# Probabilities times values in three fp32r passes, three chunks behind the scores, with the modulation sums taken early

## The diff under test

The probabilities are written twice, once rounded to fp32r and once in f32; VectorE forms the rest of the two. The values are split in the same way, the rest by GpSimd. TensorE takes three fp32r passes, and a chunk's values now stand three chunks behind its scores. The modulation sums become single rows ([1, 512]), summed around the last latent tile ahead of attention, copied back by ScalarE, stored to DRAM and broadcast to 128 partitions by DMA in the last heads; VectorE finishes them in SBUF. The load of w_o is issued two chunks later.

```diff
+        p_lo = [parts_at(f"p_lo{i}", "reg_work", 3 * S + i * 512, [P, 512]) for i in range(4)]
+        p_hi = [parts_at(f"p_hi{i}", "reg_mod", 2 * D + i * 512, [P, 512]) for i in range(4)]
+        v_hi = [parts_at(f"v_hi{i}", "reg_work", at0, [P, T, VH + 1]) for i, at0 in enumerate((6144, 10432))]
+        v_lo = [parts_at(f"v_lo{i}", "reg_mod", 4 * D + i * T * VH, [P, T, VH]) for i in range(2)]
...
+            sp.wait_ge(rows_taken, 8)
+            sp.dma_start(mod_rows, acc[0:1, 2 * D:]).then_inc(rows_stored, 16)
...
             def values(h, hp, c):
...
-                pe.wait_ge(exp_done, h * CHUNKS + (c + 1))
+                pe.wait_ge(p_rest, h * CHUNKS + (c + 1))
...
-                mm(PS[0:VH + 1, 6 + half, q0 - half * 512:q0 - half * 512 + w], v_h[hp][:, j, :], probs[c % 4][:, 0:w],
-                   j == 0, c in (3, CHUNKS - 1)).then_inc(pv_done, 1)
+                at = slice(q0 - half * 512, q0 - half * 512 + w)
+                mm(PS[0:VH + 1, 6 + half, at], v_hi[hp][:, j, :], p_hi[c % 4][:, 0:w], j == 0, False)
+                mm(PS[0:VH, 6 + half, at], v_lo[hp][:, j, :], p_hi[c % 4][:, 0:w], False, False)
+                mm(PS[0:VH + 1, 6 + half, at], v_hi[hp][:, j, :], p_lo[c % 4][:, 0:w], False,
+                   c in (3, CHUNKS - 1)).then_inc(pv_done, 1)
...
-                mm(PS[:, m % 2, :], ones[:], acc[:, sec * D + half * 512:sec * D + half * 512 + 512], True, True).then_inc(bc_done, 1)
+                mm(PS[0:1, m % 2, :], ones[:, 0:1], acc[:, 2 * D + m * 512:2 * D + m * 512 + 512], True, True).then_inc(rows_summed, 1)
...
-                    if not nxt and 4 <= c < 8:
-                        mod_row(c - 4)
-                    if c >= 2:
-                        values(h, hp, c - 2)
+                    if c >= 3:
+                        values(h, hp, c - 3)
                     elif not first:
-                        values(h - 1, np_, CHUNKS - 2 + c)
+                        values(h - 1, np_, CHUNKS - 3 + c)
...
+            for m in range(4):
+                mod_row(m)
             zn_tile(T - 1)
+            for m in range(4, 8):
+                mod_row(m)
...
+            def row_taken(m):
+                act.wait_ge(rows_summed, m + 1)
+                nc.scalar.activation(acc[0:1, 2 * D + m * 512:2 * D + m * 512 + 512], PS[0:1, m % 2, :], ACT.Copy).then_inc(rows_taken, 1)
...
+                nc.scalar.activation(p_hi[c % 4][:, 0:w], PS[:, s_bank(c), 0:w], ACT.Exp)
                 nc.scalar.activation(probs[c % 4][:, 0:w], PS[:, s_bank(c), 0:w], ACT.Exp).then_inc(exp_done, 1)
...
-                        if c == 6 and isinstance(h, int) and h == H - 2:
-                            act.wait_ge(vh_out, H)
+                        if c == 3 and isinstance(h, int) and h == H - 2:
+                            act.wait_ge(qp_done, 2 * H)
+                            act.wait_ge(rows_stored, 16)
+                            for dst, src in ((Ga, ln_g[0, 0:1, :]), (Ba, ln_b[0, 0:1, :]), (A2, mod_rows[:, 2 * D:3 * D]),
+                                             (B2, mod_rows[:, D:2 * D]), (g1p, mod_rows[:, 0:D])):
+                                act.dma_start(dst, src.broadcast_to([P, D])).then_inc(ld_ln, 16)
+                        if c == 8 and isinstance(h, int) and h == H - 2:
+                            act.wait_ge(v_rest, H)
                             act.dma_start(wo_sb, w_o[0].rearrange("(k p) n -> p k n", p=P)).then_inc(ld_wo, 16)
...
-                    if c == 2 and not first:
+                    if c == 3 and not first:
                         o_copy(h - 1, 1)
-                    if c == 6:
+                    if c == 7:
                         o_copy(h, 0)
...
+            def p_part(h, c):
+
+                w = chunk(c)[3]
+                dve.wait_ge(exp_done, h * CHUNKS + (c + 1))
+                dve_.tensor_tensor(p_lo[c % 4][:, 0:w], probs[c % 4][:, 0:w], p_hi[c % 4][:, 0:w].bitcast(F32),
+                                   ALU.subtract).then_inc(p_rest, 1)
...
                 for c in range(CHUNKS):
+                    if c < 5 or not nxt:
+                        p_part(h, c)
                     if nxt and c < 2:
                         rope(n, np_, c, c)
...
+                    if nxt and c >= 5:
+                        p_part(h, c)
+                    if not nxt:
+                        modulation(c)
...
+            def v_parts(n, np_):
+                pool.wait_ge(vh_out, n + 1)
+                g_.tensor_tensor(v_lo[np_][:], V_all[:, :, bass.ds(n, 1), :].rearrange("p t o d -> p t (o d)"),
+                                 v_hi[np_][:, :, 0:VH].bitcast(F32), ALU.subtract).then_inc(v_rest, 1)
```

More of the change, by code:

```diff
@@ L63, in build_trunk @@
     y_rows = nc.dram_tensor("y_rows", [TOPK * S, D], F32, kind="Internal").ap()
+    mod_rows = nc.dram_tensor("mod_rows", [1, 4 * D], F32, kind="Internal").ap()
     inv_rows = nc.dram_tensor("inv_rows", [2, 512], F32, kind="Internal").ap()
@@ L154, in build_trunk @@
         probs = [reg_work[:, 3 * S + i * 512:3 * S + (i + 1) * 512] for i in range(4)]
-        v_h = [reg_work[:, at0:at0 + T * (VH + 1)].rearrange("p (t d) -> p t d", t=T) for at0 in (6144, 10432)]
+        p_lo = [parts_at(f"p_lo{i}", "reg_work", 3 * S + i * 512, [P, 512]) for i in range(4)]
+        p_hi = [parts_at(f"p_hi{i}", "reg_mod", 2 * D + i * 512, [P, 512]) for i in range(4)]
+        v_hi = [parts_at(f"v_hi{i}", "reg_work", at0, [P, T, VH + 1]) for i, at0 in enumerate((6144, 10432))]
+        v_lo = [parts_at(f"v_lo{i}", "reg_mod", 4 * D + i * T * VH, [P, T, VH]) for i in range(2)]
         o_un = reg_work[:, 7168:8192].rearrange("p (a q) -> p a q", a=2)
@@ L296, in build_trunk @@
         c_ready = sem("c_ready")
-        ld_win = sem("ld_win")
+        ld_win_wv = sem("ld_win_wv")
         ld_wk = sem("ld_wk")
-        ld_wv = sem("ld_wv")
         ld_wo = sem("ld_wo")
@@ L314, in build_trunk @@
         krot_done = sem("krot_done")
-        krT_done = sem("krT_done")
+        turned_rope = sem("turned_rope")
         krT_out = sem("krT_out")
@@ L328, in build_trunk @@
         zlo_out = sem("zlo_out")
-        tab_turned = sem("tab_turned")
         tab_out = sem("tab_out")
@@ L345, in build_trunk @@
         exp_done = sem("exp_done")
+        p_rest = sem("p_rest")
+        v_rest = sem("v_rest")
         pv_done = sem("pv_done")
@@ L356, in build_trunk @@
         on_out = sem("on_out")
-        bc_done = sem("bc_done")
-        bc_out = sem("bc_out")
+        rows_summed = sem("rows_summed")
+        rows_taken = sem("rows_taken")
+        rows_stored = sem("rows_stored")
         ld_ln = sem("ld_ln")
-        ld_ln2 = sem("ld_ln2")
         ld_xs = [sem(f"ld_xs{i}") for i in range(2)]
@@ L450, in _ @@
                 sp.dma_start(pos_i[:], positions.rearrange("o (t p) -> p (o t)", p=P)).then_inc(ld_pos, 16)
-            sp.dma_start(win_sb, w_in[0].rearrange("(k p) n -> p k n", p=P)).then_inc(ld_win, 16)
+            sp.dma_start(win_sb, w_in[0].rearrange("(k p) n -> p k n", p=P)).then_inc(ld_win_wv, 16)
             sp.dma_start(x_tok[:, 4:8, :], x_t[:, 4:8, :]).then_inc(ld_x[1], 16)
@@ L481, in _ @@
             for k in range(2):
-                sp.dma_start(wv_raw[:, k, :].rearrange("p (h n) -> p h n", h=H), ukv[:, k, :, NOPE:]).then_inc(ld_wv, 16)
+                sp.dma_start(wv_raw[:, k, :].rearrange("p (h n) -> p h n", h=H), ukv[:, k, :, NOPE:]).then_inc(ld_win_wv, 16)
             load_wq(0)
@@ L527, in _ @@
             head(H - 3, False, False, True, False, 6)
-            sp.wait_ge(qp_done, 2 * H)
-            sp.dma_start(Ga, ln_g[0, 0:1, :].broadcast_to([P, D])).then_inc(ld_ln, 16)
-            sp.dma_start(Ba, ln_b[0, 0:1, :].broadcast_to([P, D])).then_inc(ld_ln, 16)
             head(H - 2, False, True, False, False, 7)
@@ L588, in _ @@
                     load_down(E - 1)
-            sp.dma_start(lng2, ln_g[0, 1:2, :].broadcast_to([P, D])).then_inc(ld_ln2, 16)
-            sp.dma_start(lnb2, ln_b[0, 1:2, :].broadcast_to([P, D])).then_inc(ld_ln2, 16)
+            sp.dma_start(lng2, ln_g[0, 1:2, :].broadcast_to([P, D])).then_inc(ld_ln, 16)
+            sp.dma_start(lnb2, ln_b[0, 1:2, :].broadcast_to([P, D])).then_inc(ld_ln, 16)
             sp.wait_ge(y_all, 1)
@@ L629, in _ @@
                 xT_group(g)
-            pe.wait_ge(ld_win, 16)
+            pe.wait_ge(ld_win_wv, 16)
             pe.wait_ge(xT_out, KD)
@@ L754, in values @@
                 half, j, q0, w, diag = chunk(c)
-                pe.wait_ge(exp_done, h * CHUNKS + (c + 1))
+                pe.wait_ge(p_rest, h * CHUNKS + (c + 1))
                 if c == 0:
-                    pe.wait_ge(vh_out, h + 1)
+                    pe.wait_ge(v_rest, h + 1)
                 if c in (0, 4) and not (isinstance(h, int) and h == 0):
                     pe.wait_ge(un_out, h * 2 - (1 - half))
-                mm(PS[0:VH + 1, 6 + half, q0 - half * 512:q0 - half * 512 + w], v_h[hp][:, j, :], probs[c % 4][:, 0:w],
```

(85 more changed lines are left out.)

## The computation

```python
mod = (silu(c) @ w_mod + b_mod)[:, None, :]
sh1, sc1, g1, sh2, sc2, g2 = jnp.split(mod, 6, axis=-1)
h = x * (1.0 + sc1) + sh1
# attention, for each of 16 heads; q and k have 64 + 32 elements, v has 64
s = (q_nope @ k_nope.T + q_rope @ k_rope.T) * scale
s = jnp.where(key_pos[None, :] <= q_pos[:, None], s, -jnp.inf)
p = jax.nn.softmax(s, axis=-1)
o = p @ v
y = o @ w_o
x = layer_norm(ALPHA * x + (1.0 + g1) * y, ln_g[0], ln_b[0])
h = x * (1.0 + sc2) + sh2
x = layer_norm(ALPHA * x + (1.0 + g2) * moe(h), ln_g[1], ln_b[1])
```

## Baseline

| what | us |
|---|---|
| median of 3 runs | 1136.7 |
| the profiled execution's own time | 1137.55 |
| its span in the trace | 1135.8 |
| TensorE busy | 1037.4 (91%) |
| VectorE busy | 738.4 (65%) |
| ScalarE busy | 434.8 (38%) |
| GpSimd busy | 334.7 (29%) |
| chain that ended last: TensorE's share | 81% |
| TensorE / VectorE / ScalarE / GpSimd busy in 425 to 448 us | 22.59 / 13.46 / 9.71 / 7.99 |

### Its profile

The page is one execution under the profiler, slowest core; times in us unless marked ns, Lnnn a source line. Parts: engine busy times, 40 slices in busy tenths (PEclk is TensorE's granted clock), DMA queues, the critical chain, the costliest instruction groups (busy, mean ns, idle before and its releaser), DMA issues.

```text
span 1135.8 us, 15430 instructions
## 1 busy us (share of the span) xinstructions
PE 1037.4 (91%) x4558; PEld 712.5 (63%) x4559; DVE 738.4 (65%) x1001; ACT 434.8 (38%) x693; POOL 334.7 (29%) x305
## 2 busy tenths in 40 slices
PE   0999799999999999999899983799999999999976
PEld 0755576666666666665478872577777777777632
DVE  8279554555454555555478888777777777777636
ACT  0342434344333344433521102445555545555402
POOL 1000213242222323222324432233333333333226
PEclk9999899999999999999899995799999999999999
DMA  9977001111111211115222236589989785699565
GB/s 345 333 270 240 7 1 19 28 17 21 21 21 17 33 21 17 26 17 169 55 66 75 75 130 242 216 325 342 351 342 353 295 319 199 247 341 359 176 239 219
DMA packets 100453, 187.12 MB, mean 165 GB/s; under 512 B 70210, under 2 KB 70210, under 8 KB 85058
## 3 DMA queue, kind: packets, MB, share of 16 engines
q1 hardware_dynamic: 88724, 165.71, 42.3%
q0 software_dynamic: 10656, 16.80, 4.3%
q10 hardware_dynamic: 1040, 4.19, 1.1%
HBM read 181.21 MB, written 27.33 MB: 184 GB/s over the span
## 4 chain that ended last, share of the span: by engine, by line
PE 81%; DVE 9%; DMA 4%; issue 3%; ACT 2%; POOL 1%; SPq 0%; DVEq 0%; ACTq 0%; POOLq 0%
PE banks L610 75%; PE banks L921 3%; DVE kT_lo L1357 1%; DMA reg_work<-reg_work 1%; DVE reg_mod L1276 1%; PE banks L620 1%; DMA reg_up<-in_w_mod_dram 1%; PE banks L938 1%; DMA reg_x<-y_rows 1%; PE banks L868 1%; DMA reg_mod<-in_b_mod_dram 1%; DVE reg_h L1378 0%; PE banks L652 0%; DVE reg_up L1360 0%; DMA reg_work<-h_rows,idx_u 0%
## 5 line engine op out<-in xcount | busy, mean ns | idle before, releaser
L1664 DVE TENSOR_TENSOR wgu_lo<-gu_ring,wgu_hi 128x2048 fp32r<-128x2048 f32 x72 | 164.5, 2286 | 90.7 <-ACT wgu_hi L1217 89.4
L1217 ACT ACTIVATE wgu_hi<-gu_ring 128x2048 fp32r x70 | 134.0, 1915 | 131.7 <-PE banks L610 128.0
L1080 ACT ACTIVATE reg_work<-banks 128x512 f32<-128x512 f32 x192 | 93.4, 489 | 231.4 <-PE banks L610 231.0
L610 PE MATMUL banks<-reg_work 128*65 128x512 f32 (+3 forms) x384 | 155.8, 488 | 0.0
L1367 DVE TENSOR_REDUCE nm<-banks 128x1 fp32r<-128x128 f32 (+7 forms) x128 | 96.1, 756 | 80.8 <-PE banks L610 79.2
L610 PE MATMUL banks<-reg_x,reg_work 128*128 x288 | 129.6, 593 | 1.7 <-DVE reg_work L1675 1.7
L610 PE MATMUL banks<-qT_hi,kT_hi 97*128 97x512 f32 x192 | 121.4, 632 | 6.2 <-DMA qT_hi<-nm 4.7
L610 PE MATMUL banks<-wgu_hi,xgT_hi 128*128 128x512 f32 x288 | 116.9, 406 | 2.8 <-DVE xgT_lo L1654 2.8
L610 PE MATMUL banks<-wgu_hi,xgT_lo 128*128 128x512 f32 x288 | 113.7, 395 | 0.0
L610 PE MATMUL banks<-wgu_lo,xgT_hi 128*128 128x512 f32 x288 | 112.9, 392 | 0.0
L610 PEld LDWEIGHTS banks<-reg_x,reg_work 128*128 128x128 f32 x288 | 52.0, 190 | 53.6 <-issue 53.6
(11 more groups left out here) (303 smaller groups left out, 2053.7 us busy)
## 6 DMA issues: line engine op xcount, KB each, us to landing
gu_ring<-in_w_gate_dram SPq DMA_DIRECT2D x32, 1024.0 KB, 6.3
gu_ring<-in_w_up_dram SPq DMA_DIRECT2D x32, 1024.0 KB, 9.3
reg_x<-in_w_down_dram SPq DMA_DIRECT2D x32, 1024.0 KB, 8.0
reg_up<-in_w_mod_dram SPq DMA_DIRECT2D x16, 1024.0 KB, 6.6
reg_x<-in_x_dram SPq DMA_DIRECT2D x2, 2048.0 KB, 14.5
reg_klo<-in_w_mod_dram SPq DMA_DIRECT2D x4, 1024.0 KB, 5.9
reg_work<-in_w_mod_dram SPq DMA_DIRECT2D x4, 1024.0 KB, 5.3
reg_work<-inv_rows SPq DMA_DIRECT2D x32, 128.0 KB, 3.8
```

The source lines that it names most:

```text
L610: return nc.tensor.matmul(o, a, b, start=start, stop=stop, skip_group_check=True)
L1080: nc.scalar.activation(probs[c % 4][:, 0:w], PS[:, s_bank(c), 0:w], ACT.Exp).then_inc(exp_done, 1)
L1217: nc.scalar.activation(wgu_hi[half][:], raw[:, :, half * 4:half * 4 + 4, :], ACT.Copy).then_inc(gu_hi, 1)
L1664: dve_.tensor_tensor(wgu_lo[half][:], raw[:, :, half * 4:half * 4 + 4, :], wgu_hi[half][:].bitcast(F32), ALU.subtract).then_inc(gu_lo, 1)
```

## Measured

The edit cost 4.6% of the run time.

The changed kernel took 1187.33 us (median of 4 runs, 1185.02 to 1197.39) against 1137.41 us: the ratio is 1.0461, 95% interval 1.0408 to 1.0514. The forecast was 1132 us with a range up to 1145. The profiled execution happens to be the longest of the four (1197.39 us, span 1195.6), so the trace is of an execution some 10 us longer than the median.

The account below looks back on a forecast made before the run. TensorE was taken to bound the attention stretch. From 1136.7 us: -5 (heads), -4 (modulation sums leaving the end), +2 (sums ahead of attention), +2 (end) gave 1131.7; predicted 1132 us, between 1121 and 1145.

Parts of the forecast that it names:

- Three fp32r passes are cheaper than full f32: Probabilities-values product, 512 columns: three passes 0.70 us against about 0.87; saves about 1.3 us a head, some 20 over sixteen.
- TensorE bounds the heads: Attention stretch: TensorE is the bound, so the time follows its queue there; heads net about 5 us faster in all.
- The second exponential finds room on ScalarE: Heads: ScalarE takes each exponential twice, 5.8 us more in a head of 23 us, yet keeps room on average.
- I put 0.6 us more there: Added TensorE wait per head at the next head's rough scores, behind three subtractions and two doubled exponentials; 0.50 us before.
- the contended case: Three of twelve subtractions slowed beside GpSimd: 1.5 us more wait a head, heads lose 9 us, 1146 us; slower overall 0.27.
- The two chains: Per head, ScalarE's doubled exponentials and VectorE's subtractions: 0.6 us at the rough scores, some 0.4 from chunk 8 on.
- worth about 4 us: End of attention: modulation sums leave the last head, 8 products of 0.87 us; gain about 4 us, ScalarE becoming the limit.
- cost 2 us: Ahead of attention: the modulation sums placed there add 2 us.
- The wait for the row of maxima, forecast to move into the last head with no sum: Later load of output weights eases the wait of 3.82 us but moves part into the last head; counted as 0.

## Looking back

### Why the prediction was wrong

The kernel became 50 us slower (1137.41 to 1187.33 us) where 5 us of gain were forecast. The main cause is VectorE's subtraction of rounded from full probabilities, twelve in each head: with them alone taken out and TensorE's passes kept, the kernel took 1138.61 us, 48.7 less. They stand in VectorE's queue, in part stretched by GpSimd's work beside them, and hold back the row maxima of the next head, without which TensorE cannot go on with that head's rough scores (the products from which the maxima are taken).

The whole splits by two of the runs. The early modulation alone took 1147.96 us. Adding the three passes, the second exponential and the split of the values, without the subtractions, gave 1138.61 us, 9.4 less. Adding the subtractions gave 1187.33.

- **Three fp32r passes are cheaper than full f32: right, the size too large. TensorE bounds the heads: true only without the subtractions.** The estimate was 1.3 us a head; its own terms (0.17 us for 512 columns, scaled by width, nothing at 128) add up to 1.4. With the subtractions out, two heads took 47.4 us instead of 49.3, so 0.95 us a head, some 15 us in all instead of 20. A 512-column product takes 0.74 us, not 0.70, where it took 0.87. Only 9.4 us of the 15 reached the time: beside the kernel with the early modulation alone, the row of maxima was waited for 7.63 us instead of 4.31 around the last head, and one row maximum 6.46 instead of 2.46.

- **The second exponential finds room on ScalarE: right as far as TensorE goes.** Without the subtractions ScalarE is busy 27.9 us in two heads of 47.4 us, and TensorE's clock is full, with no regular wait for ScalarE. Where the subtractions stay and GpSimd's query rests are cut short, VectorE waits 0.34 us for the second exponential ahead of the first row maximum; what that costs was not tried.

- **"I put 0.6 us more there": this is the step that failed.** The forecast saw that the rough scores already wait for VectorE and that three subtractions would stand ahead of the first row maximum. It priced them at uncontended durations and held the contended case, three of twelve at 1.7 us and 1146 us in all, to be the less likely one. The two chains together were put at 0.6 + 0.4 = 1.0 us a head. Measured, the subtractions cost 48.7 us, 3.0 us a head on average over sixteen, and even the unlikely case was 41 us short. Two heads take 54.6 us instead of 49.3. The 192 subtractions were busy 155.4 us; at the durations that they have beside an idle GpSimd (0.68, 0.55, 0.38 and 0.27 us for 512, 384, 256 and 128 columns, 96, 32, 32 and 32 of them) they would be busy 65.3 + 17.6 + 12.2 + 8.6 = 103.7 us. In the trace stretched ones (1.40 and 1.34 us in head 12, for 256 and 128 columns) stand between the rotation of the queries and the first row maximum, while GpSimd adds and splits the next head's queries. With those splits cut from 512 to 32 columns the kernel took 1159.33 us, 28.0 less, what the clock gave back and what the freed key rests gave included. So the overlap with GpSimd is a large part of the loss; how much of the subtractions' own price it is stays open.

- The kernel before gave the warning in one row: a key rest of 64x512 took 1.72 us where another operation of that size took 0.68. Such a stretch is not a property of that instruction but of the place; whatever stands there pays it. With three subtractions moved behind the row maxima, both key rests took the long time (3.45 us together where they took 1.78 and 0.67), and the kernel stayed at 1193.07 us.

- In the trace a 256-column subtraction started at 505.71, while a GpSimd addition ran from 505.04 to 506.82, and ended at 507.11, 0.29 us behind that addition, though it takes 0.38 alone. The Trainium skill, page "SBUF — State Buffer", section "SBUF: two separate sides", says that VectorE and GpSimd share a pair of ports as an exclusive lock: a VectorE operation with two inputs in SBUF and a GpSimd operation that reads SBUF do not share it, but the later one blocks until the first is done. By that rule the trace agrees: the end follows GpSimd's end, not the number of columns.

- **TensorE's clock was left out of the forecast.** A wait of 2.73 us, once in two heads, was followed by some 7 us at 1.2 GHz (passes 0.43 us apart instead of 0.23), and the granted clock in two heads fell from 1.00 to between 0.91 and 0.94. It is a consequence of the late row maxima: with eight idle passes put into that wait the clock rose to 0.97 to 1.00, but two heads took 53.4 us instead of 54.6 at best, and the time, 1182.83 us, is not clearly below that of the changed kernel. TensorE, back at full clock, reached the wait earlier and had 4.0 us until the row maximum instead of some 3.

- **The modulation: "worth about 4 us" at the end and "cost 2 us" ahead: both with the wrong sign.** The early modulation alone took 1147.96 us, 11.6 us more than the kernel before (1136.4 in the same session). The sums did leave TensorE's last head, but VectorE's part of it grew to operations of 128x1024 with their sources in SBUF, beside GpSimd's split of the output weights, where one took 3.39 us and the next 2.86; the sums and the normalisation of the last head stood behind them. With these operations moved behind the last head the kernel took 1141.91 us; of the 5.8 us that were left, no run shows the cause. Ahead of the heads the sums cost nothing: they filled idle time of TensorE, the granted clock of 125 to 147 us rose from 0.77 to 1.00, and the value projections started 1.4 us earlier.

- **The wait for the row of maxima, forecast to move into the last head with no sum: it moved and grew.** It was 3.82 + 0.90 us around the last head and is 0.33 + 8.01 us. What of it is due to the five broadcasts and what to the later load of the output weights was not tried and stays open.

### What to carry to other kernels

Work that is moved from TensorE to an operation with two SBUF operands on VectorE has to be priced at what such operations take beside GpSimd in that stretch of the trace, not at their mean; look for one form with two durations (here 0.68 and 1.72 us) and count what will stand in the place of the longer. An engine with idle time on average can still be late for the one hand-over that the bounding engine waits for: sum up its queue from the last release to that hand-over. Where one wait is cured by reordering, check that the stretched time does not fall to the next instruction.

### What was not expected of the hardware

- A one-source operation was stretched as well: in the kernel with the early modulation alone, adding a constant to 128x1024 elements from SBUF to SBUF took 2.86 us on VectorE beside GpSimd in the last head, and multiplying them by a constant, the same form, 0.68 us a few us later with GpSimd idle.

- Work put into idle time of TensorE can speed up what follows. The eight sums ahead of the heads cost TensorE 7.6 us. The first product behind them started 0.5 us later (133.90 instead of 133.41), but the next ones came 0.23 us apart instead of 0.43, and the value projections started 1.4 us sooner. Windows of the two kernels, before and after:

```profile
125.00:147.00 22.00, 15.47 (x66) 12.16 (x65) 14.22 (x25) 13.34 (x31) 10.22 (x14) 0.77 0.05 9
```

```profile
125.00:147.00 22.00, 20.89 (x81) 11.64 (x80) 15.48 (x27) 17.33 (x37) 11.88 (x15) 1.00 0.06 10
```
